# Modulation columns of a two-layer block: from TensorE products over a weight ring to row sums on VectorE

### What does this kernel compute?

```python
def merge_branches(branches, gate_logits, w_branch, w_out):
    gates = jax.nn.sigmoid(gate_logits)
    merged = gates[..., :D_MODEL] * (branches[0] @ w_branch[0])
    for i in range(1, N_BRANCH):
        merged = merged + gates[..., i * D_MODEL:(i + 1) * D_MODEL] * (branches[i] @ w_branch[i])
    return merged @ w_out

...

def trunk_layer(h_lat, h_ctx, c, c_ctx, w_mod, b_mod, w_in, qk_gain, sink_logit, na_rpb, w_branch,
                w_out, ln1_g, ln1_b, w_router, w_gate, w_up, w_down, ln2_g, ln2_b, rope, na_tab, with_ctx):
    m_lat = (jax.nn.silu(c) @ w_mod + b_mod)[:, None, :]
    m_ctx = jax.nn.silu(c_ctx) @ w_mod + b_mod
    sh1, sc1, g1, sh2, sc2, g2 = jnp.split(m_lat, N_MOD, -1)
    csh1, csc1, cg1, csh2, csc2, cg2 = jnp.split(m_ctx, N_MOD, -1)
    u_lat = h_lat * (1.0 + sc1) + sh1
    u_ctx = h_ctx * (1.0 + csc1) + csh1
    y_lat, y_ctx = token_mixers(u_lat, u_ctx, w_in, qk_gain, sink_logit, na_rpb, w_branch, w_out,
                                rope, na_tab, with_ctx)
    h_lat = layer_norm(DN_ALPHA * h_lat + g1 * y_lat, ln1_g, ln1_b)
    u_lat = h_lat * (1.0 + sc2) + sh2
    h_lat = layer_norm(DN_ALPHA * h_lat + g2 * expert_choice_ffn(u_lat, w_router, w_gate, w_up, w_down),
                       ln2_g, ln2_b)
    if with_ctx:
        h_ctx = layer_norm(DN_ALPHA * h_ctx + cg1 * y_ctx, ln1_g, ln1_b)
        u_ctx = h_ctx * (1.0 + csc2) + csh2
        h_ctx = layer_norm(DN_ALPHA * h_ctx + cg2 * expert_choice_ffn(u_ctx, w_router, w_gate, w_up, w_down),
                           ln2_g, ln2_b)
    return h_lat, h_ctx

...
# first_block calls trunk_layer for both layers, the second with with_ctx = False;
# second_block then runs over its latent output (an SSM layer and a GLA layer, memory attention, an MLP)
```

### What was edited?

Group 0 stays as it was, except that its SiLU is formed with tanh. The other five groups (80 tiles of 128 output features by 1024 inputs, 512 KB each, transposed on the host) leave the ring. GpSimd's queue loads them one by one into three new slots. VectorE multiplies a tile by the conditions, which lie on all partitions, and sums each row with the bias, once per condition: both streams for the first 48 tiles, the latent one alone for the last 32. `prepare` of layer 0 takes nine times three tiles, each chunk of the branch stage two and two. GpSimd issues tiles up to number 28 before quarter 2, then four behind each quarter. The conditions are kept first in the arena and then, once the rotations are done, over the part of the constants that the first layer no longer needs; the second layer loads those 1 MB again. The scratch space of dynamic DMA is set to 4096.

```diff
 CON, NCON = columns([
-    ("ident", P), ("eps", 2), ("mean", P), ("headmean", P), ("rot", P), ("rev", P), ("cos", S), ("sin", S),
-    ("dft", 2 * P), ("seqcos", 2 * S), ("seqsin", 2 * S), ("window", TB * S), ("near", 64),
-    ("causal", P), ("iota", CAP), ("chunked", P), ("carry", S)])
+    ("ident", P), ("eps", 2), ("mean", P), ("rev", P), ("window", TB * S), ("near", 64),
+    ("causal", P), ("iota", CAP), ("chunked", P), ("carry", S),
+    ("headmean", P), ("rot", P), ("cos", S), ("sin", S), ("dft", 2 * P), ("seqcos", 2 * S), ("seqsin", 2 * S)])
+FIRST = CON["headmean"][0]
+MOD_SLOTS = 3
+MOD_BOTH = 48
+MOD_TILES = 80
+MOD_PREPARE = 3
...
-    w_mod = np.concatenate([units_of(i["w_mod"][l]) for l in range(DEPTH)], 0).reshape(-1, 8, P, UNIT)
-    parts, parked = [w_mod[0]], []
+    parts, parked = [units_of(i["w_mod"][0][:, :2 * D])], []
     for l in range(DEPTH):
         w_in = units_of(i["w_in"][l])
-        parts += [w_in[:3], w_mod[1], w_in[3:7]] if l == 0 else [w_in[:7]]
+        parts.append(w_in[:7])
         for b in range(4):
-            gates = w_in[7 + 4 * ORDER[b]:11 + 4 * ORDER[b]]
-            if l == 0:
-                parts += [w_mod[2 + b][:4], gates[:1], w_mod[2 + b][4:], gates[1:]]
-            else:
-                parts.append(gates)
+            parts.append(w_in[7 + 4 * ORDER[b]:11 + 4 * ORDER[b]])
...
+def turned_modulation(w):
+    tiles = w.transpose(0, 2, 1).reshape(DEPTH, 48, P, D)
+    return np.concatenate([tiles[0, 16:], tiles[1]], 0)
...
+        slots = sb("slots", MOD_SLOTS, D)
...
+        conditions = [part(18944, 2, D), part(FIRST, 2, D, of=con)]
+        unread = [h[:, 6:8, :].rearrange("p k n -> p (k n)"), part(19968, D)]
...
+            tiles = {"n": 0}
+            def modulation_tiles(n):
+                for j in range(tiles["n"], min(tiles["n"] + n, MOD_TILES)):
+                    if j >= MOD_SLOTS:
+                        pool.wait_ge(mod_taken, j - MOD_SLOTS + 1)
+                    pool.dma_start(slots[:, j % MOD_SLOTS, :], ap["turned_mod"][j]).then_inc(mod_loaded[j % MOD_SLOTS], 16)
+                tiles["n"] = min(tiles["n"] + n, MOD_TILES)
+            pool.wait_ge(inputs_loaded, 32)
+            pool.dma_start(conditions[0].rearrange("p s k -> p (s k)"), bass.AP(ap["conditions"].tensor, 0, [[0, P], [1, 2 * D]]))\
+                .then_inc(conditions_loaded, 16)
...
                 for c in range(16):
                     q = 16 * l + c
+                    if q == 2:
+                        pool.wait_ge(conditions_ready, 1)
+                        modulation_tiles(9 * MOD_PREPARE + 2)
                     if q >= 2:
                         pool.wait_ge(branch_summed, q - 1)
                     if q == 14:
...
                         pool.dma_start(again, ap["tokens"]).then_inc(tokens_again, 16)
                     pool.dma_start(quarter[q % 2].rearrange("p k n -> p (k n)"), ap["quarters"][q])\
                         .then_inc(quarter_loaded[q % 2], 16)
+                    if 2 <= q:
+                        modulation_tiles(4)
+                if l == 0:
+                    pool.wait_ge(mod_taken, MOD_TILES)
+                    pool.dma_start(con[:, FIRST:FIRST + UNIT], ap["constants"][:, FIRST:FIRST + UNIT]).then_inc(constants_again, 16)
...
                 if l == 0:
-                    modulation()
+                    state["product"] += 2
+                    count.skip(products_taken, 2)
                 project(u, T)
                 g = claim()
                 g2 = claim()
-                pe.wait_ge(constants_loaded, 16)
+                pe.wait_ge(constants_again if l else constants_loaded, 16)
...
-                def modulation_rows(chunk, first):
...
-                def modulation_columns(chunk, n):
...
                 steps = 2 if l == 0 else 1
                 for chunk in range(16):
                     slot, c = chunk // 4, chunk % 4
                     br = ORDER[slot]
                     done = 16 * l + chunk
-                    first = state["unit"]
-                    if l == 0 and c < 2:
-                        state["unit"] += 4
                     w = unit()
                     for j in range(2):
                         if chunk == 0 and j == 0:
...
                             if chunk == 0:
                                 scores(0)
                             if l == 0:
-                                if c < 2:
-                                    modulation_rows(chunk, first)
-                                if c == 2:
-                                    modulation_columns(chunk, slot)
                                 attend(2 * chunk)
                         else:
                             last.then_inc(units_used, 1)
                     attend(steps * chunk + steps - 1)
 
                     pe.wait_ge(quarter_loaded[done % 2], 16 * (done // 2 + 1))
-                    if chunk == 0 and l:
+                    if chunk == 0:
                         pe.wait_ge(products_taken, products - 2)
-                    elif chunk:
+                    else:
                         pe.wait_ge(merged_step, done)
-                    if l == 0 and c < 2:
-                        pe.wait_ge(rows_kept, 2 * slot + c + 1)
-                    if l == 0 and c == 2:
-                        pe.wait_ge(columns_kept, slot + 1)
                     if c == 0 and br in KINDS:
                         pe.wait_ge(mixed_kept, batches_before + nb * (KINDS[br] + 1))
                     for j in range(2):
...
+            nc.scalar.preload_act_table_set("exp_and_others")
             act.wait_ge(vectors_loaded, 32)
             act.wait_ge(dve_to_act, at(dve_to_act))
-            A(cs[:, :, 0:2], V("c").rearrange("p (k s) -> p k s", s=2), ACT.Sigmoid).then_inc(act_to_dve, 1)
+            A(cs[:, :, 0:2], V("c").rearrange("p (k s) -> p k s", s=2), ACT.Tanh, scale=0.5).then_inc(act_to_dve, 1)
+            act.wait_ge(conditions_loaded, 16)
+            A(slots[:, 0:2, :], conditions[0], ACT.Tanh, scale=0.5).then_inc(conditions_turned, 1)
...
-            v.tensor_tensor(cs[:, :, 0:2], cs[:, :, 0:2], V("c").rearrange("p (k s) -> p k s", s=2), ALU.mult)\
-                .then_inc(dve_to_pe, 1)
+            link(v.scalar_tensor_tensor(cs[:, :, 0:2], cs[:, :, 0:2], 1.0, V("c").rearrange("p (k s) -> p k s", s=2),
+                                        ALU.add, ALU.mult))
+            v.tensor_scalar(cs[:, :, 0:2], cs[:, :, 0:2], 0.5, None, ALU.mult).then_inc(dve_to_pe, 1)
...
+            for l in range(DEPTH):
+                for chunk in (0, 1, 2, 4, 5):
+                    b = V("b_mod")[:, l * 48 + chunk * KT:l * 48 + (chunk + 1) * KT]
+                    if chunk in (1, 4) and l * 48 + chunk * KT >= 16:
+                        v.tensor_scalar(b, b, 1.0, None, ALU.add)
+                    if chunk in (2, 5):
+                        v.tensor_scalar(b, b, 0.5, None, ALU.mult)
+            modulated_tiles = {"n": 0, "from": conditions[0], "unread": unread[0]}
+            def modulation_tiles(n):
+                for j in range(modulated_tiles["n"], min(modulated_tiles["n"] + n, MOD_TILES)):
+                    to = 16 + j
+                    scale = 0.25 if to % 48 // KT in (2, 5) else 0.5
+                    dve.wait_ge(mod_loaded[j % MOD_SLOTS], 16 * (j // MOD_SLOTS + 1))
+                    tile = slots[:, j % MOD_SLOTS, :]
+                    if j < MOD_BOTH:
+                        if j:
+                            dve.wait_ge(unread_written, j)
+                        v.tensor_tensor_reduce(modulated_tiles["unread"], tile, modulated_tiles["from"][:, 1, :], scale,
+                                               V("b_mod")[:, to:to + 1], ALU.mult, ALU.add, mod[:, to, 1:2])\
+                            .then_inc(unread_written, 1)
+                    v.tensor_tensor_reduce(tile, tile, modulated_tiles["from"][:, 0, :], scale,
+                                           V("b_mod")[:, to:to + 1], ALU.mult, ALU.add, mod[:, to, 0:1])\
+                        .then_inc(mod_taken, 1)
+                modulated_tiles["n"] += n
+            def conditions_through():
+                dve.wait_ge(conditions_turned, 1)
+                link(v.scalar_tensor_tensor(conditions[0], slots[:, 0:2, :], 1.0, conditions[0], ALU.add, ALU.mult))
+                mark().then_inc(conditions_ready, 1)
+            def conditions_move():
+                dve.wait_ge(rotated, 2)
+                link(v.tensor_copy(conditions[1], conditions[0]))
+                modulated_tiles["from"], modulated_tiles["unread"] = conditions[1], unread[1]
...
             def prepare(l, T):
 
                 ns = T // S
+                def beside():
+                    if l == 0:
+                        modulation_tiles(MOD_PREPARE)
+                if l == 0:
+                    conditions_through()
                 g = product()
                 taken(v.tensor_copy(qk[:, 0:2, 0:T], ps[:, g:g + 2, 0:T]))
+                beside()
```

(40 more changed lines are left out.)

### What did one profiled run look like?

How to read it: one execution, slowest core, us unless ns; L and a number is a source line. 1 busy time by engine, 2 the same in 40 slices (tenths; PEclk the granted TensorE clock), 3 DMA queues, 4 the chain that set the end, 5 groups by cost and what they waited for, 6 DMA issues and landing times.

```text
span 3018.9 us, 39044 instructions
## 1 busy us (share of the span) xinstructions
PE 2853.3 (95%) x16360; PEld 2016.2 (67%) x16360; DVE 917.7 (30%) x1927; ACT 354.2 (12%) x718; POOL 55.6 (2%) x97
## 2 busy tenths in 40 slices
PE   7999999998898889999988898999999999999998
PEld 3554444476565667788744454488788887888887
DVE  1232331352222233432411111178733202333211
ACT  0022220120000002121200000011211001012000
POOL 1000000000000001000000000000000000000000
PEclk9999999999999999999999999999999999999999
DMA  8442345159999993233699999944242443342441
GB/s 335 167 160 109 119 153 219 70 230 420 421 420 421 420 407 114 95 105 129 259 421 421 421 407 421 421 156 140 94 140 99 152 153 126 127 145 98 154 153 42
DMA packets 97804, 684.03 MB, mean 227 GB/s; under 512 B 11632, under 2 KB 12784, under 8 KB 17136
## 3 DMA queue, kind: packets, MB, share of 16 engines
q1 hardware_dynamic: 90912, 654.93, 55.1%
q0 software_dynamic: 6736, 26.74, 2.7%
HBM read 678.22 MB, written 3.41 MB: 226 GB/s over the span
## 4 chain that ended last, share of the span: by engine, by line
PE 75%; DMA 22%; DVE 2%; issue 1%; ACT 1%; SPq 0%; DVEq 0%; ACTq 0%
PE ps L650 30%; DMA ring<-units 22%; PE ps L925 11%; PE ps L1089 6%; PE ps L954 3%; PE ps L1406 2%; PE ps L1240 2%; PE ps L1104 2%; PE ps L750 1%; PE ps L746 1%; PE ps L1047 1%; PE ps L974 1%; PE ps L839 1%; PE ps L860 1%; PE ps L1077 1%; PE ps L1455 1%
## 5 line engine op out<-in xcount | busy, mean ns | idle before, releaser
L650 PE MATMUL ps<-h,ring 128*128 128x256 f32 (+1 forms) x2176 | 507.0, 395 | 6.6 <-ACT h L1585 6.6
L650 PEld LDWEIGHTS ps<-h,ring 128*128 128x128 f32 x2176 | 416.8, 192 | 94.9 <-issue 39.5
L1104 PE MATMUL ps<-ring,arena 128*32 128x256 f32 x2992 | 370.0, 385 | 48.0 <-DMA ring<-units 47.3
L1089 PE MATMUL ps<-ring,arena 128*64 128x256 f32 x3072 | 351.0, 384 | 58.6 <-DMA ring<-units 55.1
L1089 PEld LDWEIGHTS ps<-ring,arena 128*64 128x64 f32 x3072 | 237.0, 138 | 165.3 <-issue 81.3
L925 PE MATMUL ps<-u,ring 128*128 128x512 f32 (+1 forms) x1024 | 339.2, 487 | 0.0
L1104 PEld LDWEIGHTS ps<-ring,arena 128*32 128x32 f32 x2992 | 181.2, 110 | 228.7 <-DMA ring<-units 95.3
L650 PE MATMUL ps<-arena,ring 128*128 128x256 f32 x1408 | 305.6, 379 | 1.3 <-DVE arena L2749 1.3
L650 PEld LDWEIGHTS ps<-arena,ring 128*128 128x128 f32 x1408 | 267.4, 190 | 38.0 <-DVE arena L2666 1.7
L925 PEld LDWEIGHTS ps<-u,ring 128*128 128x128 f32 x1024 | 193.6, 190 | 133.1 <-issue 119.6
L2370 DVE COPY u<-ps 32x512 f32<-32x512 f32 (+1 forms) x128 | 70.8, 554 | 209.8 <-PE ps L1104 117.2
(11 more groups left out here) (376 smaller groups left out, 2595.0 us busy)
## 6 DMA issues: line engine op xcount, KB each, us to landing
ring<-units SPq DMA_DIRECT2D x619, 1024.0 KB, 13.4
arena<-quarters POOLq DMA_DIRECT2D x32, 256.0 KB, 3.0
arena<-units POOLq DMA_DIRECT2D x3, 1024.0 KB, 7.1
h<-tokens SPq DMA_DIRECT2D x1, 2048.0 KB, 24.6
arena<-neighbours POOLq DMA_DIRECT2D x32, 64.0 KB, 6.4
arena<-tokens POOLq DMA_DIRECT2D x1, 2048.0 KB, 8.7
arena<-memory POOLq DMA_DIRECT2D x2, 1024.0 KB, 6.3
con<-constants SPq DMA_DIRECT2D x1, 1712.0 KB, 21.8
```

The source lines that it names most:

```text
L650: last = nc.tensor.matmul(ps[:, g + j, 0:n], w[:, kt, j * P:(j + 1) * P], rhs[:, q * KT + kt, 0:n], start=(q == 0 and kt == 0), stop=(q == ...
L1089: last = nc.tensor.matmul(ps[j * slots:(j + 1) * slots, bank, lo:lo + UC], lhsT[:, kt, 0:slots], w[j][:, kt, :], start=(kt == 0), stop=(kt ...
L1104: last = nc.tensor.matmul(ps[j % 4 * slots:(j % 4 + 1) * slots, banks[j // 4], 0:UC], lhsT[:, kt, 0:slots], w[j][:, kt, :], start=(kt == 0 ...
```

### How long did it take before?

| | |
|---|---|
| median of 3 runs | 3020.94 us (3017.74 to 3021.81) |
| span of the profiled execution | 3018.9 us |
| TensorE busy | 2853.3 us (95%) |
| VectorE busy | 917.7 us (30%) |
| ScalarE busy | 354.2 us (12%) |
| DMA, mean over the span | 227 GB/s |
| chain that ended last | PE 75%, DMA 22%, DVE 2% |

### Faster or slower?

New time over old: 1.0328, so slower.

The kernel took 3116.83 us (median of 4 runs, 3115.83 to 3121.98) against 3020.05 us before on the same chip: ratio 1.0328, 95% interval [1.0315, 1.0341], slower by 97 us. Slower was forecast, but by 61 us, and the time lies just above the range.

What follows compares the result with a forecast made beforehand. The prediction took the order of waits in the first layer's branch stage, where TensorE had worked without a pause, as the main cost. It summed 85 + 4 - 28 = +61 us to 3082 us, range 3045 to 3115.

Steps and rivals of the forecast that it cites:

- the sum: Whole kernel: 85 us of branch-stage stops plus 4 in the preparation minus 28 of removed TensorE work, +61 us.
- Stops behind the branch product: First layer's branch stage: late tiles delay VectorE's next softmax and TensorE waits; about 90 us, taken as 85.
- One condition or two: Branch stage: a stop costs about 9.5 us in five chunks with both conditions, 7 in six with one.
- The preparation: Before the branch stage: softmax 0 starts near 170 us, not 167.1; the 10 us gain is lost and 4 more.
- The removed TensorE work: Branch stage: seven half groups of modulation rows, 26 us, and 2 us of transposes leave TensorE, 28 us.
- No effect later: Later layer and experts: they see the same ring of prefetched units and no gain.
- The other side: Whole kernel: waits hide under gate columns, VectorE keeps up, 28 + 10 us count, about 2983 us; faster had chance 0.08.

### Why the direction was right and the size too small

**The steps that failed** are two terms of the sum. The stops of TensorE in the branch stage were put at 85 us and measured 110, because the matmuls behind them ran partly at half clock, which the sum left out. The loss in the preparation was put at 4 us and measured 19.6. The removed work came out as counted, and the rest of the kernel took 6 us less, which was not forecast. Together that is 25 + 16 - 6 = 35 us, by which the 96 us between the two profiled executions exceed the 61 us forecast.

**The main cause of the outcome** is the order in which GpSimd issues tiles. After the change the last two tiles that VectorE takes in each chunk of the branch stage are issued only behind the branch product of that chunk, VectorE waits for them ahead of the next softmax, and TensorE waits for that softmax. Issuing two more tiles at the outset, with nothing else changed, took 110 us off (3116.8 to 3007.4 us) and turned 3.3% slower into 0.35% faster (ratio 0.9965, interval [0.9954, 0.9976]). VectorE's new work is not the main part: with reductions of 16 columns in place of 1024 and the late issue kept, the kernel still took 3081.3 us, 2.2% more than before the change.

**Stops behind the branch product: mechanism right, size too small.** The prediction took 4.7 us from the product to the first tile, four reductions and the softmax path, 14 us against 6.9 us of gate columns, and counted 85 to 90 us for the eleven stops. The path was right: behind the first branch product the tile landed 5.0 us and the transposes began 14.3 us after the product's end. Pure standing still was even less than counted, 74 us by the windows with and without the late issue. The prediction let the merge and ScalarE's copies add 2 to 3 us to each stop; TensorE's waits for ScalarE's copies rose only from 1.7 to 8.6 us over the whole stage, 0.6 us for each stop, and its waits for the merge were 1.3 us in all. What the term left out is the clock. In the kernel before the stage ran at a granted clock of 1.00. After the change it ran at 0.88 on average: at each of the eleven stops the grant fell from 2.4 to 1.2 GHz while TensorE stood and was still there when it went on, about 106 us of half clock in the stage against none before. The same matmuls took 358.2 us in place of 322.4, 36 us more. In the chain after the change, 16 matmuls of gate columns took up to 8.2 us behind a stop where they take 6.9 to 7.1 at the full clock. The Trainium skill, "TensorE: Matmul & The Clock Gate", Part 1, says that the default state is throttled and that activity releases the throttle; the trace agrees, with 0.88 in the stage with stops and 1.00 in the same stage without them. The stop and its clock together are 110 us where the sum had 85. Two errors partly cancel in that: the idle time was counted 11 us too high (85 against 74), and the 36 us of slower matmuls were counted as nothing.

**One condition or two: a smaller difference than forecast.** The prediction had 9.5 us for a stop with four reductions and 7 for one with two. From chunk to chunk the late issue cost 10.2 us on average in the first five and 9.6 in the last six. Split by what TensorE did, that is 7.2 us of standing still and 2.9 of slower matmuls in the first five, and 6.1 and 3.5 in the last six. So two reductions fewer saved 1.2 us of idle time, and the clock took half of it back. Why they saved 1.2 us and not the 2.4 that two reductions take was not tested.

**The preparation: the term that was furthest off for its size.** The prediction followed VectorE's order by hand and had softmax 0 near 170 us, where the loss of the preparation would be 4 us. It came at 183.6, and the first branch product 19.6 us later than before. What was missed is a late start, and that VectorE had nothing to spare after it. The first three tiles were issued at 71.4 us and landed at 77.0, behind GpSimd's 16 loads of neighbour rows, and VectorE's copies of the first keys, which TensorE needs, stood behind their reductions. The chain after the change shows it, and the pieces called "issue" between its reductions are time in which VectorE runs the second reduction of a tile:

```profile
60.03 9.63 issue
69.66 0.62 POOL arena L575
70.28 1.08 POOL arena L587 x2
71.36 5.59 DMA slots<-turned_mod
76.98 1.28 DVE h L2089
78.33 1.06 issue
79.48 1.20 DVE h L2089
...
83.09 1.20 DVE slots L2092
...
87.02 0.70 DVE arena L2118
87.76 16.61 PE ps L683 x32
```

TensorE's waits from 60 to 200 us after the change (us in total, times, longest us):

```profile
PE ps L683 <- DVE arena L2118: 9.5, 1, 9.5
PE ps L873 <- DVE arena L2191: 8.6, 1, 8.6
PE ps L894 <- DVE arena L2224: 7.2, 1, 7.2
```

TensorE stood for 9.5 us up to 87.8, and then, at first at half clock, took 16.6 us for a projection of 13.7. The other two rows, 8.6 and 7.2 us, are stops just before and behind softmax 0; the kernel before waited for VectorE 1.7 us in the same window. Slow landings are a small part: the longest in the chain took 6.9 us from its issue at 139.8 us, and VectorE stood for 1.2 us of them. From 120 to 180 us VectorE was busy for 58.6 of 60 us. With the first tiles issued at 47 us the first branch product came 10 us earlier. With reductions of 16 columns it came 22 us earlier, or 15 where two more tiles were also issued at the outset. So both the late start and the 54 reductions hold the preparation back. How the two share what they overlap in was not separated further.

**The removed TensorE work: right.** The prediction counted 28 us for the modulation rows and transposes of the branch stage. With the tiles in time, the stage is 324.1 us against 351.8 before, 27.7 less. The 10 us of modulation work and its stop in the preparation were counted as lost to VectorE, and they were: with the first three tiles ahead of the neighbour rows and two more tiles at the outset the kernel took 2997.7 us, and its first branch product is still 8 us later than before the change.

**No effect later: nearly right.** Behind the last branch product the profiled executions took 2472.8 us after and 2478.6 before; in the six other profiled executions this part took 2472.5 to 2476.5 us, and no cause was sought.

**The other side.** The prediction put 2983 us on the case in which all waits hide and VectorE keeps up. With the tiles two earlier and reductions of 16 columns the kernel took 2988.6 us. So nearly all of that gain was there for a VectorE with next to no new work. With full reductions the best order tried took 2997.7 us (ratio 0.9927, interval [0.9911, 0.9944]), which keeps about 22 of the 38 us; in the order of the change the late issue of the tiles outweighed it.

### What carries over to other kernels?

Work moved to an idle engine is paid in its place in that engine's order, not in its busy share: ask for each piece which event releases its operand and what stands behind it in the same queue. Here VectorE did 94 us of reductions in the branch stage at no cost (324.1 us with and without them), once the last two tiles of each chunk were issued one branch product earlier. When you forecast a stop of TensorE that comes back every chunk, add the matmuls that follow it at half clock: here 36 us on top of 74.

### What did the runs show of the hardware?

- The half clock that came with the stops added half again to their cost (36 us to 74 us), and it went away with them (granted clock 0.88 and 1.00 for the same instructions). Each of the eleven stops, of 3.5 to 8.0 us, had its own stretch of 7.5 to 11 us at half clock.
- With the scratch space of dynamic DMA at 4096, GpSimd's sixteenth load in a row was issued 7.8 us late (9.6 us after the change), where all sixteen went out without a pause before. It cost nothing by itself (ratio 1.0006, interval [0.9997, 1.0016]), and what is queued behind it comes later: two quarters at 66.7 in place of 58.9 us.
- A 512 KB tile on GpSimd's queue took 4.2 us from issue to landing in the median, 3.3 at best and 9.8 at worst. The Trainium skill, "DMA: Bandwidth & Descriptors", section "Anatomy of one DMA — SWDGE (gpsimd) path", fits 2.0 us and the bytes over 436 GB/s; as an estimate that is 3.2 us for a tile. The best landing agrees, and the median beside the weight stream is a microsecond longer.
